# Output weights split during the streams' attention, and first channel-mixing weights during the output projection

**Profile.** One profiled execution on the slowest core, in us unless ns is written; L12 is line 12 of the kernel. 1 busy time (PEld: TensorE's weight loads), 2 busy tenths in 40 slices (PEclk: granted clock), 3 DMA queues, 4 the chain that ended last, 5 costly groups with the idle time before them and its releaser, 6 DMA issues. The chain is left out here.

```text
span 3468.5 us, 50484 instructions
## 1 busy us (share of the span) xinstructions
PE 3159.5 (91%) x17260; PEld 2653.2 (76%) x17260; DVE 1988.9 (57%) x3373; ACT 1447.7 (42%) x2465; POOL 257.3 (7%) x262
## 2 busy tenths in 40 slices
PE   4999998579999999788697899999999999999997
PEld 2999997158877878555586688888888888888886
DVE  3656664558977879643465455565556555544444
ACT  2344343058877878533232333333333333222221
POOL 0000000111111111111000000020002000200001
PEclk7999999689999999898898899999999999999999
DMA  5567565853434341397776522253225222522211
GB/s 191 196 216 247 188 227 181 257 160 90 112 77 111 82 119 46 121 319 237 198 223 199 192 96 96 85 205 97 97 85 206 97 97 85 204 69 73 73 61 43
DMA packets 350196, 499.16 MB, mean 144 GB/s; under 512 B 24848, under 2 KB 282392, under 8 KB 343385
## 3 DMA queue, kind: packets, MB, share of 16 engines
q1 hardware_dynamic: 338253, 453.81, 41.8%
q0 software_dynamic: 11808, 43.79, 3.5%
HBM read 377.14 MB, written 107.95 MB: 140 GB/s over the span
## 5 line engine op out<-in xcount | busy, mean ns | idle before, releaser
L2285 PE MATMUL c_psu<-c_hT,c_up_hi 128*128 128x512 f32 x2048 | 677.3, 405 | 26.6 <-DVE c_up_lo L2209 19.3
L2230 DVE TENSOR_TENSOR c_ff<-c_ff,c_psd 128x512 f32<-128x512 f32 x544 | 365.8, 685 | 245.2 <-PE c_psd L2300 245.2
L2285 PEld LDWEIGHTS c_psu<-c_hT,c_up_hi 128*128 128x128 f32 x2048 | 386.5, 189 | 110.4 <-issue 19.7
L2300 PE MATMUL c_psd<-c_dn_hi,c_a_hi 128*128 128x512 f32 x1088 | 424.3, 390 | 0.0
L2300 PE MATMUL c_psd<-c_dn_hi,c_a_lo 128*128 128x512 f32 x1088 | 423.4, 389 | 0.0
L2300 PE MATMUL c_psd<-c_dn_lo,c_a_hi 128*128 128x512 f32 x1088 | 423.3, 389 | 0.0
L2285 PE MATMUL c_psu<-c_hT,c_up_lo 128*128 128x512 f32 x1024 | 414.1, 404 | 0.0
L632 PE MATMUL p_psm<-p_whi,p_hT_hi 128*128 128x384 f32 (+1 forms) x952 | 322.0, 338 | 17.0 <-DVE p_wlo L525 9.8
L2218 DVE TENSOR_TENSOR c_a_lo<-c_relu,c_a_hi 128x512 fp32r<-128x512 f32 (+1 forms) x128 | 92.7, 725 | 420.2 <-ACT c_a_hi L2176 420.2
L632 PE MATMUL p_psm<-p_whi,p_hT_lo 128*128 128x384 f32 (+1 forms) x952 | 316.1, 332 | 0.0
L632 PE MATMUL p_psm<-p_wlo,p_hT_hi 128*128 128x384 f32 (+1 forms) x952 | 311.8, 328 | 0.0
(11 more groups left out here) (235 smaller groups left out, 5530.2 us busy)
## 6 DMA issues: line engine op xcount, KB each, us to landing
c_up_raw<-in_w_up_dram SPq DMA_DIRECT2D x64, 1024.0 KB, 5.5
c_dn_raw<-in_w_down_dram SPq DMA_DIRECT2D x64, 1024.0 KB, 5.0
p_raw<-in_w_in_dram SPq DMA_DIRECT2D x24, 1536.0 KB, 7.5
s_krows<-in_cache_k_dram SPq DMA_DIRECT2D x16, 1536.0 KB, 6.6
s_vrows<-in_cache_v_dram POOLq DMA_DIRECT2D x16, 1536.0 KB, 7.6
o_wm<-in_w_mod_dram SPq DMA_DIRECT2D x16, 1024.0 KB, 7.1
q_split<-p_split SPq DMA_DIRECT2D x34, 384.0 KB, 2.3
k_split<-p_split SPq DMA_DIRECT2D x34, 384.0 KB, 2.4
```

Source lines behind the costliest of these rows:

```text
L2230: dve.tensor_tensor(out, out, ps_d[bank_of(u, p, last)][:], ALU.add).then_inc(dn_free, 1)
L2285: done = pe.matmul(ps_u[g][:, 0, :], w[p][:, k, f], x[:, k, 0:RB], start=begin, stop=end)
L2300: done = pe.matmul(ps_d[bank_of(u, p, last)][:], a[p][:, g, rows], w[p][:, g, cols], start=(g == 0 and j == 0), stop=(g == G - 1 and j == 2))
```

**Timings so far.**

| what | value |
|---|---|
| median of 3 runs | 3468.93 us |
| profiled execution's own time | 3469.96 us |
| its span | 3468.5 us |
| TensorE matmuls busy | 3159.5 us (91%) |
| VectorE, ScalarE busy | 1988.9 us (57%), 1447.7 us (42%) |
| mean granted TensorE clock | 0.951 |
| w_out split of one slice, ScalarE / VectorE (mean of 8) | 1059 ns / 1225 ns |
| TensorE busy in 1650 to 1700 us | 25.61 us of 50 |
| TensorE busy in 1900 to 1950 us | 30.37 us of 50 |

**Computes.**

```python
# D_MODEL 1024, N_HEADS 12, HEAD_DIM 64, D_FF 4096, POOL_WIDTH 256, PAST_LEN 1024
h = modulate(rms_norm(x), sh1, sc1)
proj = h @ w_in                          # pooling input, q, k, v, forget logits
pool_y = pool_mixer(u, hist, ...)        # 256 columns
att = fox_prompt(q, k, v, F)             # prompt, or, for the streams:
att = fox_block(q, k_all, v_all, F_q, F_all, ...)   # cached keys first, then new ones
mix = concatenate([pool_y, att])         # [rows, 1024]
x = x + g1 * (mix @ w_out)               # output projection
h2 = modulate(rms_norm(x), sh2, sc2)
ff = square(relu(h2 @ w_up)) @ w_down    # channel mixing
x = x + g2 * ff
```

**Patch.** Two sets of buffers are allocated ahead of their stage and outlive the one in which they are filled, with semaphores that are freed only at the end of the kernel.

OutEarly holds one raw slice of w_out (before: two), all its split slices and the first tile of mixT. In the streams' attention each stream loads one slice at its start, and splits it behind its second group.

UpEarly holds the channel mixing's first raw and split w_up, the raw w_down and the gates. They are loaded in the output projection before tile 12's step, where ScalarE and VectorE also split w_up; a second w_up load follows. The output projection and the channel mixing no longer do this work.

```diff
+class OutEarly:
+        self.w_raw = sb("out_wraw", [P, D])
+        self.w_hi = sb("out_whi", [P, KT, D], F32R)
+        self.w_lo = sb("out_wlo", [P, KT, D], F32R)
+        self.m = sb("out_m0", [P, KT, P])
...
+class UpEarly:
+    G = 2
+        self.up_raw = sb("c_up_raw", [P, KT, self.G * P])
+        self.up_hi = sb("c_up_hi0", [P, KT, self.G * P], F32R)
+        self.up_lo = sb("c_up_lo0", [P, KT, self.G * P], F32R)
+        self.dn_raw = sb("c_dn_raw", [P, self.G, D])
+        self.gate = sb("c_gate", [P, 2, D])
...
 def stream_attention(nc, t, sems, early):
...
         def _(sp):
...
+            sp.dma_start(early.m[:], mix_rows[:, :, 0:P]).then_inc(early.m_in, 16)
             def body(b):
+                wait_past(sp, early.w_ready, b)
+                sp.dma_start(early.w_raw[:], t["w_out"][0, bass.ds(b * P, P), :]).then_inc(early.w_in, 16)
                 for s in range(2):
                     g = 2 * b + s
                     wait_past(sp, S["k_turned"], 6 * (g - 1))
...
         def _(act):
...
                     soft(g, s)
+                act.wait_ge(early.w_in, 16 * (b + 1))
+                act.activation(early.w_hi[:, bass.ds(b, 1), :].rearrange("p o d -> p (o d)"), early.w_raw[:], ACT.Copy
+                               ).then_inc(early.w_hi_ready, 1)
...
         def _(dve):
...
                         values(g - 1, 1 - s)
+                dve.wait_ge(early.w_hi_ready, b + 1)
+                dve.tensor_tensor(early.w_lo[:, bass.ds(b, 1), :].rearrange("p o d -> p (o d)"), early.w_raw[:],
+                                  early.w_hi[:, bass.ds(b, 1), :].rearrange("p o d -> p (o d)").bitcast(F32),
+                                  ALU.subtract).then_inc(early.w_ready, 1)
...
 def out_projection(nc, t, sems, early, up):
...
-            load_mix(0, 0)
-            for k in range(2):
-                sp.dma_start(w_raw[:, k, :], t["w_out"][0, k * P:(k + 1) * P, :]).then_inc(w_in[k], 16)
+            load_mix(0, 1)
             load_x(0, 0)
-            load_mix(0, 1)
-            for k in range(2, KT):
-                sp.wait_ge(w_ready, k - 1)
-                sp.dma_start(w_raw[:, k % 2, :], t["w_out"][0, k * P:(k + 1) * P, :]).then_inc(w_in[k % 2], 16)
...
+            def load_up_early():
+                cols = t["w_up"][0].rearrange("(k p) f -> p k f", p=P)
+                sp.dma_start(up.up_raw[:], cols[:, :, 0:up.G * P]).then_inc(up.up_in, 16)
+                sp.dma_start(up.gate[:, 0, :], t["mod"][0:1, 5 * D:].broadcast_to([P, D])).then_inc(up.gates_in, 16)
...
+                sp.dma_start(up.dn_raw[:], t["w_down"][0][0:up.G * P, :].rearrange("(g p) d -> p g d", p=P)
+                             ).then_inc(up.dn_in, 16)
+                sp.wait_ge(up.up_ready, 1)
+                sp.dma_start(up.up_raw[:], cols[:, :, up.G * P:2 * up.G * P]).then_inc(up.up_in, 16)
+            over_tiles(sp, step, load_up_early)
...
+            def split_up_early():
+                act.wait_ge(up.up_in, 16)
+                act.activation(up.up_hi[:], up.up_raw[:], ACT.Copy).then_inc(up.up_hi_ready, 1)
+            over_tiles(act, step, split_up_early)
...
+            def split_up_early():
+                dve.wait_ge(up.up_hi_ready, 1)
+                dve.tensor_tensor(up.up_lo[:], up.up_raw[:], up.up_hi[:].bitcast(F32), ALU.subtract).then_inc(up.up_ready, 1)
+            over_tiles(dve, step, split_up_early)
...
 def channel_mixing(nc, t, sems, early):
...
-            load_up(0, 0)
             load_hT(0, False)
-            sp.dma_start(gate[:, 0, :], t["mod"][0:1, 5 * D:].broadcast_to([P, D])).then_inc(gates_in, 16)
...
-            load_up(1, 1)
-            load_down(0, 0)
...
-            split_up(0, 0)
             split_up(1, 1)
```

More of the change, by code:

```diff
@@ L1420, in _, with __init__, stream_attention @@
             pairs(pe, body)
-def stream_attention(nc, t, sems):
+class OutEarly:
+    def __init__(self, nc, ctx, sems):
+        sb = lambda name, shape, dt=F32: ctx.enter_context(nc.sbuf_tensor(name, shape, dt, side="right"))
+        self.w_raw = sb("out_wraw", [P, D])
+        self.w_hi = sb("out_whi", [P, KT, D], F32R)
+        self.w_lo = sb("out_wlo", [P, KT, D], F32R)
+        self.m = sb("out_m0", [P, KT, P])
+        self.m_hi = sb("out_mhi0", [P, KT, P], F32R)
+        self.m_lo = sb("out_mlo0", [P, KT, P], F32R)
+        self.w_in, self.w_hi_ready, self.w_ready = sems("out_w_in"), sems("out_w_hi_ready"), sems("out_w_ready")
+        self.m_in, self.m_hi_ready, self.m_ready = sems("out_m_in0"), sems("out_m_hi_ready"), sems("out_m_ready")
+class UpEarly:
+    G = 2
+    def __init__(self, nc, ctx, sems):
+        sb = lambda name, shape, dt=F32: ctx.enter_context(nc.sbuf_tensor(name, shape, dt))
+        self.up_raw = sb("c_up_raw", [P, KT, self.G * P])
[3 more added lines that the diff above has]
+        self.gate = sb("c_gate", [P, 2, D])
+        self.up_in, self.dn_in, self.gates_in = sems("c_up_in"), sems("c_dn_in"), sems("c_gates_in")
+        self.up_hi_ready, self.up_ready = sems("c_up_hi_ready"), sems("c_up_ready")
+def stream_attention(nc, t, sems, early):
     PAIRS = HG // 2
@@ L1480, in _ @@
                 sp.dma_start(mask[NEW * m:NEW * (m + 1), :], mask[0:NEW, :]).then_inc(S["mask_in"], 16)
+            mix_rows = t["mixT"].rearrange("(k p) r -> p k r", p=P)
+            sp.dma_start(early.m[:], mix_rows[:, :, 0:P]).then_inc(early.m_in, 16)
             def body(b):
+                wait_past(sp, early.w_ready, b)
+                sp.dma_start(early.w_raw[:], t["w_out"][0, bass.ds(b * P, P), :]).then_inc(early.w_in, 16)
                 for s in range(2):
@@ L1562, in body @@
                     soft(g, s)
+                act.wait_ge(early.w_in, 16 * (b + 1))
+                act.activation(early.w_hi[:, bass.ds(b, 1), :].rearrange("p o d -> p (o d)"), early.w_raw[:], ACT.Copy
+                               ).then_inc(early.w_hi_ready, 1)
+                if isinstance(b, int) and b == 0:
+                    act.wait_ge(early.m_in, 16)
+                    act.activation(early.m_hi[:], early.m[:], ACT.Copy).then_inc(early.m_hi_ready, 1)
             groups(act, body)
@@ L1631, in body @@
                         values(g - 1, 1 - s)
+                dve.wait_ge(early.w_hi_ready, b + 1)
+                dve.tensor_tensor(early.w_lo[:, bass.ds(b, 1), :].rearrange("p o d -> p (o d)"), early.w_raw[:],
+                                  early.w_hi[:, bass.ds(b, 1), :].rearrange("p o d -> p (o d)").bitcast(F32),
+                                  ALU.subtract).then_inc(early.w_ready, 1)
+                if isinstance(b, int) and b == 0:
+                    dve.wait_ge(early.m_hi_ready, 1)
+                    dve.tensor_tensor(early.m_lo[:], early.m[:], early.m_hi[:].bitcast(F32),
+                                      ALU.subtract).then_inc(early.m_ready, 1)
             groups(dve, body)
@@ L1719, in _, with out_projection @@
             turn_out(GROUPS - 1)
-def out_projection(nc, t, sems):
+def out_projection(nc, t, sems, early, up):
     N = QT + 1
@@ L1730, in out_projection @@
         sb = lambda name, shape, dt=F32: ctx.enter_context(nc.sbuf_tensor(name, shape, dt))
[L1731 to L1736, removed]
+        w_hi, w_lo = early.w_hi, early.w_lo
+        m = [early.m, sb("out_m1", [P, KT, P])]
+        m_hi = [early.m_hi, sb("out_mhi1", [P, KT, P], F32R)]
+        m_lo = [early.m_lo, sb("out_mlo1", [P, KT, P], F32R)]
         x = sb("out_x", [P, 2, D])
@@ L1753, in out_projection @@
         ident0, ident_ready = sems("out_ident0"), sems("out_ident_ready")
-        w_in = [sems(f"out_w_in{i}") for i in range(2)]
-        w_hi_ready, w_ready = sems("out_w_hi_ready"), sems("out_w_ready")
-        m_in = [sems(f"out_m_in{i}") for i in range(2)]
+        m_in = [early.m_in, sems("out_m_in1")]
         x_in = [sems(f"out_x_in{i}") for i in range(2)]
-        m_hi_ready, m_ready, projected = sems("out_m_hi_ready"), sems("out_m_ready"), sems("out_projected")
+        m_hi_ready, m_ready, projected = early.m_hi_ready, early.m_ready, sems("out_projected")
         gated, x2_ready, squared, rms_ready = sems("out_gated"), sems("out_x2_ready"), sems("out_squared"), sems("out_rms_ready")
@@ L1781, in which, with over_tiles @@
             return 1 if isinstance(i, int) and number(i, k) == N - 1 else 0
-        def over_tiles(eng, step):
+        def over_tiles(eng, step, then=None):
             for k in range(2):
@@ L1789, in over_tiles @@
                     step(i, k)
+            if then is not None:
+                then()
             for k in range(2):
@@ L1848, in step @@
                 store_hT(i, k)
-            over_tiles(sp, step)
+            def load_up_early():
+                cols = t["w_up"][0].rearrange("(k p) f -> p k f", p=P)
+                sp.dma_start(up.up_raw[:], cols[:, :, 0:up.G * P]).then_inc(up.up_in, 16)
+                sp.dma_start(up.gate[:, 0, :], t["mod"][0:1, 5 * D:].broadcast_to([P, D])).then_inc(up.gates_in, 16)
```

(59 more changed lines are left out.)

**Outcome.** The edit cost 2.4% of the run time.

The changed kernel takes 3552.23 us (median of 4 runs, 3543.89 to 3554.88) against 3468.73 us in the same comparison: a ratio of 1.024, 95% interval 1.0217 to 1.0262, that is 75 to 91 us slower.

| stage, from its first instruction to the next stage's | before, us | after, us | difference |
|---|---|---|---|
| all before the streams' attention | 1441.43 | 1437.20 | -4.2 |
| streams' attention | 212.52 | 307.93 | +95.4 |
| output projection | 248.15 | 240.11 | -8.0 |
| channel mixing | 1566.40 | 1557.16 | -9.2 |

What follows compares the result with a forecast made beforehand. TensorE's matmuls were taken to bound the whole kernel, with chains at edges or between groups bounding each touched stage. Sum: 3469 - 21 - 9 + 9 + 1 + 80 = 3529 us, between 3497 and 3550.

Steps and rivals of the forecast that it cites:

- The main cause: Streams' attention: the sync queue waits at each stream's start for the previous weight split, delaying key loads; about 80 us lost.
- lands about 8 us later: Streams' attention: key load leaves some 2.4 us after the last exponential, behind another 0.5 MB, and lands about 8 us later.
- 11 us for each of seven streams: Streams' attention: loss per stream from the late key load, 77 us over seven streams.
- 80 us with the first: Streams' attention: 77 us for seven streams and about 3 more at the first, whose keys queue behind 1 MB.
- The splits: Streams' attention: ScalarE (1.06 us) and VectorE (1.23 us) split weights after the stream's last exponential; the queue's wait needs this.
- outlook to the other side: Whole kernel: key loads land in time, splits fit idle time, tail stall stays small; about 3442 us, faster given 0.06.
- The start of the output projection: Output projection: weights ready at about 1654.7 and earlier gate loads allow the first transpose at about 1683; 21 us saved.
- The early split in the output projection: Tile 11: split holds ScalarE and VectorE until its 1 MB lands; tile 14's split is late, TensorE stands about 9 us.
- The channel mixing: Channel mixing: 19.31 us of idle shrink to about 15 and the 4.31 us stall goes; 9 us saved.
- One more barrier: One barrier added by the change, place not given: costs 1 us.

**Why the direction came out as predicted and the size did not.**

The forecast was 60 us slower, 3529 us with an upper bound of 3550. Measured are 3552.23 us, 83.5 us slower. The cause was forecast, its size was not.

**The main cause.** In the streams' attention the changed kernel's sync queue waits, at each stream's start, until the previous stream's weight slice has been split, since there is one raw buffer. All key loads behind that wait in the queue are held up, though their own buffers are free. With only this wait added to the kernel before, it took 3546.77 us (ratio 1.0214, interval 1.0189 to 1.0239). With everything of the change kept and only this wait and its load moved behind the stream's key loads, it took 3484.0 us (ratio 1.0036). The streams' stage went from 212.5 to 307.9 us by the change, to 286.7 us by the wait alone, and to 236.5 us with the wait moved. So the wait by itself makes 74 of the 95 us that the stage lost.

**The mis-sized step: "lands about 8 us later", 11 us for each of seven streams, 80 us with the first.** The streams' stage grew by 95.4 us. The first stream took 2.8 us longer (3 were forecast), the other seven 13.4 us each (from one stream's last exponential to the next one's), 94 us instead of 77, and the stage's end was 1.5 us shorter. The forecast let a stream's first key load leave 2.4 us behind the end of the last exponential and land 8 us after that; with the exponential's own 1.16 us that is 11.6 us, taken as 11. In the trace the load left 3.2 us behind it in the mean, mainly because the queue first issues the weight load (0.65 us), and took 9.1 us to land (7.9 to 10.4). Before, it left some 18 us ahead of its use, and key loads took 6.6 us in the median.

The landing was slower because of the 0.5 MB weight load ahead of the keys. With the weight load issued behind the stream's first key load instead, and all else as in the change, that key load took 6.4 to 6.9 us, TensorE's wait fell from 14.2 to 11.3 us per stream and the kernel took 3535.15 us. The Trainium skill says in "DMA: Bandwidth & Descriptors", section "Two DMAs through the same engine are not ordered", that within one queue of a DMA engine descriptors start in order; what that load cost the keys behind it agrees (9.1 us against 6.7). With the wait alone, in the kernel before, the key load left only 0.4 us behind the exponential but took 8.9 us in the mean; in six of seven streams a value load of the same size was still under way when it left. Whether that was the reason stays open.

**The splits.** The forecast counted them only as a delay of the wait's release, and its outlook to the other side let them fit into idle time. By themselves, in the kernel before, they cost 21 us (3490.86 us, ratio 1.0061), though ScalarE and VectorE are busy only about a third of that stage. The split stands in their order between the exponential and the next group's key copies, for which TensorE waits: its idle time in the stage grew by 10.2 us, and its waits for those copies from 22 to 33 us. The other 9.4 us of the stage's 19.6 are TensorE's same matmuls at a lower mean granted clock (0.81 instead of 0.85), and no run shows whether the splits brought that about. In the changed kernel the splits count as the forecast had it, as part of what delays the key load.

**The start of the output projection: 21 us forecast, 22.0 measured.** Its first transposes stand 28.95 us behind the stage's start instead of 50.93, because the weights are ready and the gate loads are issued some 20 us earlier.

**The early split in the output projection: 9 us forecast, about 13 measured.** From the store of tile 11 to the end of the stage it takes 69.7 us instead of 56.6 (1915.50 to 1985.24, against 1845.53 to 1902.10). TensorE stands 10.46 us, and its first matmuls behind that take 1.22 us a pair instead of the usual 0.6. ScalarE waits 12.93 us for the 1 MB it is to split; VectorE's half of that split follows, and behind it the low part of the tile for which TensorE stands. The loss was seen, its size taken too small.

**The channel mixing: 9 us forecast, 9.2 measured.** The idle time at its start fell from 19.31 to 14.28 us, and the later stall of 4.31 us is gone; what TensorE now waits for is the load of its first activations.

**One more barrier: 1 us forecast.** No row shows it by itself; from the issue of the last store to the kernel's end it takes 7.1 us instead of 6.8.

Forecast and measurement thus differ by 15 us in the streams and 4 us at the early split; 4.2 us less ahead of the streams, which the change does not touch, hide part of that. The stage times add up to the 73.9 us of the profiled execution, which was the fastest of its kernel. Where the other 10 us of the medians' difference lie, no trace shows.

**What to carry to other kernels.**

A queue that issues loads runs in order: a wait put at its front for a new, unimportant load also holds up every prefetch behind it, so ask what stands behind each wait, and put a load that nothing needs soon at the back. The Trainium skill's rule in "DMA: Bandwidth & Descriptors", section "Rules for kernel authors", to issue a load early and wait for it late, was kept here for the new load and broken for the key loads that it pushed back (by the wait alone TensorE stood 11.2 us for keys in each of seven streams). A burst's order matters too: the load that is needed first should leave first, which was worth some 3 us per stream. And work moved into an engine's idle time is free only where that engine's next instruction isn't on the chain: 2.3 us of splitting made a stream 1.2 to 1.7 us longer at an equal granted clock, on engines that were busy about a third of the time. Last, a median over loads of two kinds can hide the one that is waited for: it read 9.9 us with the wait alone and also with the weight load behind the first key load, while the loads that TensorE waited for took 8.9 us in the mean there and 6.7 here.

**What the runs showed of the hardware that had not been expected.**

What a key load of 1.5 MB took went with what had left just ahead of it, and not with the mean DMA share of the stage. Spread over the stage, at a share of 0.83, it took 6.6 us in the median. As the first of a burst, at a share of 0.67 (the weight load behind the first key load), it took 6.4 to 6.9 us. Behind 0.5 MB, at a share of 0.64 (the changed kernel), it took 7.9 to 10.4 us. With the wait alone, at a share of 0.62, it took 7.6 to 10.3 us, in most streams with a value load still under way. So a low mean share says little of what one load will take. The row is that of the kernel with the wait alone, in the columns of the stretch view:

```profile
1444.31:1730.98 286.67, 165.61 (x1708) 116.86 (x1708) 76.81 (x182) 65.28 (x128) 28.86 (x53) 0.76 0.62 204
```

TensorE's mean granted clock in that stage was lower in every kernel in which it idled longer: 0.85 of full speed before, 0.81 with the splits alone, 0.82 with the wait moved behind the key loads, 0.77 in the changed kernel, 0.76 with the wait alone, and 0.75 with the weight load behind the first key load. The same 1708 matmuls took 160.24 us before and up to 169.64 us (the splits alone).
